# Where the second layer's conditioning weights are multiplied: ten of twelve halves in the first FFN instead of five

## The diff under test

Layer 1 has twelve halves (six vectors of two halves). Before, units 0 to 4 of the first FFN do one each, after their second tile, and the token mixing does seven: one in the first tile's v chunks, two in each of the other three tiles'. After, units 0 to 4 do two each, one after the second tile and one after the third, and the token mixing does two, in the second tile's v chunks (the gate of the second FFN, whose buffer the first FFN still reads). The plan of the loads follows: while a unit runs, three slots hold its weights, two now hold the halves and one the next unit's gate weights, so the next unit's up weights load when the first half is released and its down weights when the second is.

```diff
@@ weight_plan
-        p += unit(0, 0) + [a1[0]] + unit(0, 1)[:2] + unit(0, 1)[2:]
+        p += unit(0, 0) + a1[0:2] + unit(0, 1)
         for u in range(1, 5):
             nx = unit(0, u + 1)
-            p += [a1[u]] + nx
-        p += [('wv', h) for h in range(4)] + [('wu', 0, 0), a1[5]] + [('wu', 0, h) for h in (1, 2, 3)]
+            p += a1[2 * u:2 * u + 2] + nx
+        p += [('wv', h) for h in range(4)] + [('wu', 0, h) for h in range(4)]
         for t in range(NTI):
             if t:
                 p += [('wu', t, h) for h in range(4)]
-            if t < 3:
-                p += [a1[6 + 2 * t], a1[7 + 2 * t]]
+            if t == 0:
+                p += a1[10:12]
             wo = [('wo', t, h) for h in range(4)]
@@ ffn_phase
-                if i == 1 and u < len(ada):
-                    ada_half(*ada[u])
+                if i in (1, 2) and 2 * u + i - 1 < len(ada):
+                    ada_half(*ada[2 * u + i - 1])
@@ gmlp_phase
         for q in range(4):
             v_chunk(pt[0], q)
-            if q == 1:
-                ada_half(1, 2, 1, (ps4['n'] % 2) * 4 + 3)
...
-                    if q in (1, 2):
-                        ada_half(1, 3 + i, q - 1, (ps4['n'] % 2) * 4 + 3)
+                    if i == 0 and q in (1, 2):
+                        ada_half(1, 5, q - 1, (ps4['n'] % 2) * 4 + 3)
@@ end of the program
-              ada=[(1, 0, 0), (1, 0, 1), (1, 1, 0), (1, 1, 1), (1, 2, 0)], last_tile=ffn0_last, done=(0, 1))
+              ada=[(1, j, h) for j in range(5) for h in (0, 1)], last_tile=ffn0_last, done=(0, 1))
```

## The computation

```python
cs = jax.nn.silu(c)
for i in range(DEPTH):                                   # DEPTH = 2, D_MODEL = 1024
    mod = cs @ w_ada[i] + b_ada[i]                       # (B, 6D)
    sh1, sc1, g1, sh2, sc2, g2 = jnp.split(mod, 6, axis=-1)
    h = modulate(rmsnorm(x, norm_mix_g[i]), sh1, sc1)
    ...                                                  # conv_module (i = 0) or gmlp_module (i = 1)
    x = x + g1[:, None, :] * out
    h = modulate(rmsnorm(x, norm_ffn_g[i]), sh2, sc2)
    x = x + g2[:, None, :] * swiglu(h, ffn_w_gate[i], ffn_w_up[i], ffn_w_down[i])
return rmsnorm(x, final_norm_g), ...
```

## Where the time went without the edit

| | us |
|---|---|
| median of 3 runs (lowest, highest) | 1888.66 (1888.25, 1889.32) |
| profiled execution | 1891.19 |
| its span, slowest core (all cores) | 1889.7 (1872.5 to 1889.7) |
| PE busy | 1679.0 (89%) |
| DVE busy | 917.0 (49%) |
| ACT busy | 604.8 (32%) |
| loads of conditioning weights | 24 of 1024 KB, median 10.0 to landing |

### Profiler output for the unedited kernel

One profiled execution on the slowest core, in us unless ns is written; L12 is line 12 of the kernel. 1 busy time (PEld: TensorE's weight loads), 2 busy tenths in 40 slices (PEclk: granted clock), 3 DMA queues, 4 the chain that ended last, 5 costly groups with the idle time before them and its releaser, 6 DMA issues.

```text
span 1889.7 us, 27878 instructions; the slowest of 8 cores (1872.5 to 1889.7 us)
## 1 busy us (share of the span) xinstructions
PE 1679.0 (89%) x10184; PEld 815.7 (43%) x10184; DVE 917.0 (49%) x1584; ACT 604.8 (32%) x864; POOL 69.5 (4%) x118
## 2 busy tenths in 40 slices
PE   1778988858999999998979898988899999999997
PEld 0334545423444444444444444433334444444443
DVE  1354584743434355434555455653544334353446
ACT  2445565746211101114232333424451111111143
POOL 1110000000000000000000000000000000000000
PEclk7888999978999999999989999999999999999998
DMA  9972478073233045130526641536230301230013
GB/s 178 211 187 48 94 180 203 8 211 68 33 56 64 12 67 89 23 67 1 105 56 135 170 121 67 136 89 177 90 67 1 67 11 24 49 71 16 1 47 134
DMA packets 41898, 162.39 MB, mean 86 GB/s; under 512 B 3328, under 2 KB 15360, under 8 KB 27778
## 3 DMA queue, kind: packets, MB, share of 16 engines
q0 software_dynamic: 17568, 112.87, 29.6%
q1 hardware_dynamic: 24196, 47.73, 7.8%
HBM read 214.07 MB, written 27.72 MB: 128 GB/s over the span
## 4 chain that ended last, share of the span: by engine, by line
PE 72%; DVE 8%; ACT 8%; DMA 6%; issue 5%; DVEq 0%; ACTq 0%; POOL 0%; SPq 0%; POOLq 0%
PE PS L444 68%; PE PS L453 4%; DMA Wada<-w_ada 2%; ACT L465 1%; DVE ST L1427 1%; ACT HF L465 1%; DMA scr_z<-ZT 1%; ACT HB L465 1%; DMA Wgo<-scr_wo 1%; DMA scr_b<-BBR 1%; DVE X L481 1%; DVE ST L481 1%; ACT V L465 1%; ACT H L465 1%; DMA Wgo<-w_out 1%
## 5 line engine op out<-in xcount | busy, mean ns | idle before, releaser
L444 PE MATMUL PS<-HF,Wg 128*128 128x512 bf16 x1408 | 341.8, 387 | 28.3 <-ACT HF L465 27.3
L444 PE MATMUL PS<-HF,Wu 128*128 128x512 bf16 x1408 | 335.2, 381 | 0.0
L465 ACT ACTIVATE SGT<-PS 128x512 f32<-128x512 f32 x176 | 104.7, 596 | 689.4 <-PE PS L444 638.6
L444 PE MATMUL PS<-HID,Wd 128*128 128x512 bf16 (+1 forms) x1440 | 316.6, 377 | 5.7 <-DVE HID L469 4.5
L469 DVE TENSOR_TENSOR HID<-SGT,PS 128x512 bf16<-128x512 f32 x176 | 120.7, 687 | 412.8 <-PE PS L444 388.4
L481 DVE SCALAR_TENSOR_TENSOR X<-PS,MOD,X 128x512 f32<-128x512 f32 (+1 forms) x392 | 263.1, 733 | 106.6 <-PE PS L444 106.6
L444 PEld LDWEIGHTS PS<-HF,Wg 128*128 128x128 bf16 x1408 | 138.5, 99 | 197.5 <-issue 40.2
L444 PEld LDWEIGHTS PS<-HID,Wd 128*128 128x128 bf16 x1440 | 140.2, 98 | 170.6 <-issue 12.8
L444 PEld LDWEIGHTS PS<-HF,Wu 128*128 128x128 bf16 x1408 | 138.5, 98 | 169.8 <-issue 7.4
L444 PE MATMUL PS<-Wv,H 128*128 128x512 bf16 x512 | 126.7, 392 | 18.8 <-DVE MOD L469 13.7
L444 PE MATMUL PS<-HB,Wpw 128*128 128x512 bf16 x512 | 121.6, 398 | 23.1 <-ACT HB L465 17.8
(11 more groups left out here) (181 smaller groups left out, 1388.4 us busy)
## 6 DMA issues: line engine op xcount, KB each, us to landing
Wada<-w_ada POOLq DMA_DIRECT2D x24, 1024.0 KB, 10.0
Wgu<-scr_wu POOLq DMA_DIRECT2D x12, 1024.0 KB, 6.0
Wgo<-scr_wo POOLq DMA_DIRECT2D x12, 1024.0 KB, 5.6
Wg<-w_gate POOLq DMA_DIRECT2D x10, 1024.0 KB, 10.0
Wu<-w_up POOLq DMA_DIRECT2D x10, 1024.0 KB, 13.2
Wd<-w_down POOLq DMA_DIRECT2D x10, 1024.0 KB, 11.4
X<-xp SPq DMA_DIRECT2D x8, 1024.0 KB, 16.3
Wpw<-w_pw POOLq DMA_DIRECT2D x6, 1024.0 KB, 18.4
```

The lines of the kernel that those rows point to most:

```text
L444: ins = pe.matmul(out, lhsT=l, rhs=r, start=(first and i == 0), stop=(last and i == n - 1))
L465: return S.comp('act', lambda a, o=out, i=in_, f=func, kw=kw: a.activation(out=o, in_=i, func=f, **kw), reads, writes)
```

## Forecast, written ahead of the run

The prediction took PE to set the pace in both the first FFN and the token mixing's v chunks. Its sum was 1888.7 - 9.8 (waits removed) + 2 (given back) = 1881 us, range 1875 to 1889.

## On the chip

Faster: a run takes 0.59% less time than it did.

The changed kernel takes 1876.48 us (median of six runs, 1875.08 to 1879.28) against 1888.99 us for the kernel before (median of six). One of those six, at 2033.64 us, fell in a slower state of the chip and does not enter the ratio. The ratio is 0.9941, with a 95% interval of 0.9928 to 0.9953: 11 us faster, and 12.5 us by the medians. The forecast was 1881 us, 7.7 us faster, in a range of 1875 to 1889.

What follows compares the result with a forecast made beforehand.

Steps and rivals of the forecast that it cites:

- The cause: Token mixing's v chunks: a half's bias addition queues behind DVE's normalisation, so the next chunk's last 512 columns find their bank occupied.
- The price of the waits: Token mixing: seven halves cost PE 13.7 us of waiting; five of the seven leave, saving 9.8 us.
- given back by later waits: Token mixing: with chunks closer together, ACT and DVE lag PE more and the output phase may wait; 2 us over three tiles.
- The matmuls that moved: A half's 32 small matmuls hold PE about 0.8 us, should cost the same in the first FFN, and drop out.
- No half in the first FFN made PE wait for its bias addition: First FFN: the half gets the bank that has been free longest, so its wait there was priced at nothing.
- The way to the other side: First FFN: next unit's up and down weights late by some 4 us at five units, 20 us, giving 1901 us; slower 0.08.
- The output weights: A later output phase: the 6.7 us wait for output weights stays, being behind loads that the change does not move.

## Looking back

### Why the prediction was right, and what its sum left out

**The cause, as forecast.** The change saves time because five bias additions no longer stand between two v chunks. In the token mixing such an addition waits in the vector engine's queue behind the normalisation of the chunk before, and it reads a bank that the next chunk needs: PE waited 13.7 us for seven of them before and 3.5 us for two after, on the cores profiled as the slowest. That this wait is the main cause was shown by putting it back: with the five groups of small matmuls put back alone, the kernel kept its gain (0.9881 of the kernel before); with five additions of 0.22 us behind them it lost all of it (1.0002), and the token mixing grew by 12.2 us, 10.1 of them idle time.

**The price of the waits.** The forecast took 9.8 us for five of seven waits; they fell by 9.7 us in the median of the cores (13.4 to 3.7). It allowed 2 us to be given back by later waits, as PE would come sooner to what ScalarE and the vector engine had still to do behind a chunk. The token mixing's idle time fell by 8.6 us, so about 1 came back. Part of it is as forecast: PE's wait for the decode tokens' squared rows, right behind the fourth tile's v chunks, grew from 1.6 to 3.0 us, whatever the order of the PSUM banks. But the net sum holds waits that the forecast did not have in mind: a wait of 2.79 us behind the third tile's v chunks came with a new order of the banks and went when the old one was restored; in exchange, waits for an operation of the vector engine (MX, 3.0 us) had fallen away.

**What the sum left out.** The forecast of 7.7 us fell short of the 11 to 12.5 measured mainly because it counted only idle time. Behind a wait of 2.11 us in the fourth tile's v chunks the granted clock was 0.55 for 3.6 us, and eight matmuls took 3.28 us instead of 1.89. Putting the additions back cost 10.1 us of idle time and, by the granted clock, 2.5 us of longer work. Between the kernel before and after, the mixing shrank by 16.1 us: 8.6 of idle time, 4.05 of matmuls that moved (five halves of 0.81 us), and 3.4 that are left; the granted clock gives 3.7 for these (18.9 to 15.2 us lost to it). The cores differ by several us in that figure, so it is a rough one. The time measured lies near the lower end of the forecast's range, 1875 us, but no term of the forecast led down there: for the size of the gain beyond the waits the range was merely wide enough.

**The matmuls that moved.** They were put down as costing the same in the first FFN, and so left out. The first FFN grew by 2.6 us for the five, while 4.05 us left the mixing. In a unit where PE never waits, 86.1 us became 86.9, the price of the matmuls; in the stretch from unit 0's third tile into unit 1, where PE waited 3.67 us for ScalarE before, the half fell into that wait (2.84 us after), and the stretch kept its 70.1 us. No half in the first FFN made PE wait for its bias addition, as forecast. In the mixing, once the additions were gone, the same matmuls were worth only 2.1 us. The step was right to about 2 us.

**The way to the other side.** It was feared that the next unit's up and down weights, loaded later, would come too late, for 20 us. Nothing of this happened: PE waited for no such load in the first FFN on any core, with DMA busy for 0.32 of a stretch in which PE was busy throughout.

**The output weights.** The wait for them was forecast to stay, and stayed: 6.7 us before, 5.0 after, on the cores profiled as the slowest. Slots free of halves brought the mixing little by themselves: with the five waits put back and the slots left free it took 454.9 us, against 456.7 before; without the waits this was not measured. The other alignment of the PSUM banks, which the forecast did not think of, moved waits from one phase to the next; with the old alignment restored the mixing took 440.4 us against 440.6.

### What to carry to other kernels

A small product that is squeezed between two large ones costs what its evacuation waits for, not what its matmuls take: look at which bank it borrows, who needs that bank next, and how long the queue of the engine that empties it is. (Another bank for the half, or another place for its addition in the queue, was not tried here.) Price a gap of PE by the idle time and by the clock behind it; here five gaps put back cost 10.1 us of idle time and some 2.5 us by the clock. And a wait that is taken away is best confirmed by putting it back alone, on resident data, without the loads that moved with it.

### What the runs showed of the hardware

After some of PE's waits of about 2.1 us in the kernel before the granted clock was the lower one (0.55 over the 3.6 us behind the wait that ended at 1251.40), and after others of the same length it was not (1.00 over the 3.6 us behind the one that ended at 1151.39, where the next eight matmuls took 1.89 us). Even the same wait of the same program differs from core to core: the one that ended at 1151.39 on core 3 ended at 1148.30 on core 0, was 2.11 us long on both, and on core 0 the next eight matmuls took 2.71 us, with a granted clock of 0.50 from 1149.2 to 1152.6. Which it will be was not to be read from the gap's length alone.
